# Order on TensorE beside the expert rows: the chain's step first, the group's weighted sums second

## The diff under test

In `tail` of TensorE's program the two lines of the loop over groups change places. The programs of the other engines stay as they are.

```diff
             next(beside[0])
             for phase in range(4):
                 for g in range(STEPS):
+                    next(beside[phase], None)
                     rows(phase, g)
-                    next(beside[phase], None)
                 for _ in beside[phase]:
                     pass
```

## The computation

```python
def peer_ffn(h, w_q, sub_keys, u, v):            # for each chunk of 128 tokens
    q = (xc @ w_q).reshape(128, 8, 2, 128)
    s = einsum('thpd,pnd->thpn', q, sub_keys)
    sv, si = top_k(s, 16)                        # then top 16 of the 16 x 16 sums
    top_s, pos = top_k(cand_s, 16)               # idx: 128 experts for each token
    g = softmax(top_s)
    act = gelu(einsum('td,thkd->thk', xc, u[idx]))
    return einsum('thk,thkd->td', g * act, v[idx])

# second block, layer 0: conv mixer (before the tail), expert layer 0
#               layer 1: diff_attention, expert layer 1
x = layer_norm(ALPHA * x + gate * f, ln_g, ln_b)   # after each
```

## The kernel as it stood

| what | before |
|---|---|
| median of 3 runs | 3071.14 us (3070.72 to 3072.8) |
| profiled execution | 3072.37 us, span 3069.4 us |
| PE busy | 2648.3 us (86%) |
| DVE busy | 1652.1 us (54%) |
| ACT busy | 621.6 us (20%) |
| POOL busy | 714.9 us (23%) |
| DMA | 931.42 MB, mean 303 GB/s |
| first and last gather issued | at 1619.1 and 3038.7 us |

### Profiler output for the unedited kernel

The page is one execution under the profiler, slowest core; times in us unless marked ns, Lnnn a source line. Parts: engine busy times, 40 slices in busy tenths (PEclk is TensorE's granted clock), DMA queues, the critical chain, the costliest instruction groups (busy, mean ns, idle before and its releaser), DMA issues.

```text
span 3069.4 us, 26023 instructions
## 1 busy us (share of the span) xinstructions
PE 2648.3 (86%) x9547; PEld 1623.2 (53%) x9547; DVE 1652.1 (54%) x3314; ACT 621.6 (20%) x1808; POOL 714.9 (23%) x727
## 2 busy tenths in 40 slices
PE   6999979998999788889688977799987999877776
PEld 3874548855884557656555522364533655432222
DVE  3453134514453435554567887635579465884444
ACT  1000210001000110000003333324233352332222
POOL 1110000100110001110103454423345343453432
PEclk7999989998999789899899999999999999999999
DMA  8884517845784417776619999999999999999997
GB/s 285 290 303 147 178 55 234 301 144 168 254 302 153 151 55 271 253 271 219 247 38 400 422 421 420 420 407 419 421 421 403 421 421 421 421 397 423 421 421 319
DMA packets 258773, 931.42 MB, mean 303 GB/s; under 512 B 20765, under 2 KB 121285, under 8 KB 185942
## 3 DMA queue, kind: packets, MB, share of 16 engines
q0 software_dynamic: 111024, 672.84, 54.7%
q1 hardware_dynamic: 147622, 256.92, 23.5%
HBM read 928.65 MB, written 1.05 MB: 303 GB/s over the span
## 4 chain that ended last, share of the span: by engine, by line
PE 55%; DMA 25%; DVE 13%; ACT 3%; issue 2%; POOL 1%; DVEq 0%; POOLq 0%
DMA ring<-in_peer_uv_dram,lamt 19%; PE psW L808 15%; PE psF L760 12%; PE psF L1086 11%; DMA mring<-in_ada_w_dram 4%; DVE ring L2081 3%; PE psW L1156 3%; PE psW L721 3%; PE psW L730 2%; PE psW L741 2%; DVE macc L1683 2%; PE psM L669 1%; DMA mring<-in_tail_w_dram 1%; POOL ring L586 1%; PE psW L1168 1%
## 5 line engine op out<-in xcount | busy, mean ns | idle before, releaser
L1086 PE MATMUL psF<-ring,p_diag 128*128 128x512 f32 x2048 | 966.9, 618 | 228.9 <-ACT p_diag L1443 228.9
L2081 DVE SCALAR_TENSOR_TENSOR ring<-ring,h 128x1024 f32<-128x1024 f32 x512 | 621.7, 1225 | 431.9 <-DMA ring<-in_peer_uv_dram,lamt 428.7
L586 POOL DMA_INDIRECT ring<-in_peer_uv_dram,lamt x512 | 578.5, 1130 | 937.1 <-PE psF L1086 809.8
L1086 PEld LDWEIGHTS psF<-ring,p_diag 128*128 128x128 f32 x2048 | 383.0, 195 | 762.9 <-issue 393.9
L808 PE MATMUL psW<-hT,ring 128*128 128x256 f32 x2560 | 565.1, 382 | 0.0
L808 PEld LDWEIGHTS psW<-hT,ring 128*128 128x128 f32 x2560 | 490.9, 192 | 85.3 <-issue 19.4
L1683 DVE SCALAR_TENSOR_TENSOR macc<-mring,cact,macc 128x512 f32<-128x512 f32 x420 | 315.6, 751 | 78.6 <-DMA mring<-in_ada_w_dram 60.8
L760 PE MATMUL psF<-ring,arena 128*128 128x512 f32 x768 | 335.4, 596 | 12.6 <-DVE arena L2006 11.9
L760 PEld LDWEIGHTS psF<-ring,arena 128*128 128x128 f32 x768 | 146.5, 191 | 199.1 <-issue 182.8
L447 POOL DMA_DIRECT2D mring<-in_cond_w_dram x66 | 50.9, 771 | 824.3 <-DVE macc L1683 622.9
L1436 ACT ACTIVATE small<-small 128x2 f32<-128x2 f32 x256 | 51.9, 203 | 726.9 <-DVE ring L2081 722.8
(11 more groups left out here) (272 smaller groups left out, 1989.6 us busy)
## 6 DMA issues: line engine op xcount, KB each, us to landing
ring<-in_ffn_w_gu_dram SPq DMA_DIRECT2D x88, 1024.0 KB, 7.8
mring<-in_cond_w_dram POOLq DMA_DIRECT2D x66, 1024.0 KB, 6.3
mring<-in_tail_w_dram SPq DMA_DIRECT2D x56, 1024.0 KB
mring<-in_ada_w_dram POOLq DMA_DIRECT2D x48, 1024.0 KB, 6.5
ring<-in_ffn_w_down_dram SPq DMA_DIRECT2D x20, 2048.0 KB, 7.9
ring<-in_gla_w_in_dram SPq DMA_DIRECT2D x6, 2048.0 KB, 8.0
ring<-in_conv_w_in_dram SPq DMA_DIRECT2D x6, 2048.0 KB, 8.0
mring<-in_kv_cond_w_dram POOLq DMA_DIRECT2D x8, 1024.0 KB, 6.8
```

The costliest lines, as they stand in the source:

```text
L586: pool.indirect_dma_start(out=pair(n % PAIRS), out_offset=None, in_=rows, in_offset=bass.IndirectOffsetOnAxis(ap=s_idx[:, c:c + 1], axis=0 ...
L1086: ins = pe.matmul(psF[:, b, f * HALF:(f + 1) * HALF], p_diag[:, n % PAIRS, :], row_v(n % PAIRS)[:, f * HALF:(f + 1) * HALF], start=(i == 0 ...
L2081: dve.scalar_tensor_tensor(row_u(c), row_u(c), 1.0, h[:, b, :], ALU.mult, ALU.mult, accum_out=p_dots[:, c:c + 1]).then_inc(dot_done, 1)
```

## A guess before measuring

The prediction took the DMA engines to bound the kernel in the stretch touched. It added 0.5 to 1 us at each of two phase starts: 3071.1 + 1.5 = 3072.6 us, range 3065 to 3081.

## Timing with the edit

Run time stayed within half a per cent, up by 0.15%.

| | before | after |
|---|---|---|
| median | 3071.14 us (19 runs, 3069.76 to 3075.56) | 3076.3 us (19 runs, 3072.64 to 3083.37) |
| ratio | | 1.0015, 95% interval 1.0008 to 1.0022 |
| profiled execution | 3072.37 us, span 3069.4 us | 3072.64 us, span 3070.9 us |
| PE / DVE / ACT / POOL busy | 2648.3 / 1652.1 / 621.6 / 714.9 us | 2653.4 / 1652.5 / 618.8 / 717.6 us |
| first and last gather issued | 1619.1 and 3038.7 us | 1618.4 and 3040.3 us |

The kernel became slower by 0.15%, 4.6 us by the ratio. The profiled execution after was the shortest of its 19 and that of before lies 1.2 us above its median, so the rows show less than the median's loss: between the first and the last gather lie 1421.9 us, before 1419.6.

A forecast was written before the change was run, and what follows sets the result against it.

The forecast's parts named there:

- What bounds the kernel: Stretch the change touches: DMA engines bound it, almost every 20 us window at 418 to 422 GB/s, DMA share 1.01.
- The sums at the start of the third phase move to 2379.2: Third phase start: transposes put first wait for VectorE's block until 2378.18, so the sums begin 2.2 us later.
- The ring mostly absorbs this: Gather ring of eight pairs, third phase start: mostly absorbs buffers coming free 2 to 6 us later.
- The term: Two phase starts: 0.5 to 1 us added to each, 1.5 us in the forecast sum.
- the dips at the start of the third and fourth phase: Two phase starts where the DMA share was 0.87, 2.6 us of idle DMA in 20 us; taken as what is at stake.
- the likeliest class: Whole kernel: time within 0.2% of before, chance 0.66; faster by over 0.2% 0.13, slower by over 0.2% 0.21.

The follow-up runs named there:

- the worst experiment: The change, with TensorE's chain in the second and third phase one group further ahead, against the kernel before: 3112.88 us, ratio 1.0133.

## Review

### Why the prediction was right, and which step was wrong

**What bounds the kernel: right.** The prediction held that the DMA engines bound the stretch. Call lost time what a stretch is longer than its bytes would take at 421 GB/s, the rate of a full window: before, 10.2 of the 1400 us from 1630 to 3030 are lost, after 12.8, and in the worst experiment 51.2 of 1443 us. The Trainium skill ("DMA: Bandwidth & Descriptors", Measured) has 425 GB/s for a long transfer by one core with its neighbour idle; the full windows here mostly show 418 to 424.

**The main cause.** The chain is TensorE's work beside the gathered rows, one step for each group of two rows, 64 groups in a phase. With its step first, TensorE returns the gather buffers later at the same point of the chain, gathers are issued later (the 193rd of 512 at 2156.19 us instead of 2148.13), and the DMA engines fall below their full rate inside the chain. In the profiled executions the lost time outside the starts of the third and fourth phase goes from 2.9 to 10.1 us (before: 10.2 less 7.3; after: 12.8 less 2.7), above all in the attention of the third phase (0 to 3.6 us) and in groups 4 to 7 of the second (0.7 to 2.9). TensorE itself idles no longer than before, 216.0 us against 219.8: it waits ahead of the sums now and not behind the previous ones. A dose shows the direction: with the chain two groups ahead instead of one the kernel took 3112.88 us, a ratio of 1.0133 (1.0118 to 1.0149), with 51.2 us of lost time and gathers up to 53 us later.

**Two ways to be late.** One is a step that waits for VectorE in the same group; matmuls run in program order, so the sums behind it wait too. The timeline before, at group 25 of the second phase:

```profile
2126.71 3.70 PE L1086 MATMUL psF<-ring,p_diag 128*128 128x512 f32 x8 [2.23 <-ACT p_diag L1443]
2130.25 1.04 PE L1057 MATMUL psW<-ident,h 128*128 128x128 f32 x8
```

and after:

```profile
2129.26 1.97 PE L1057 MATMUL psW<-ident,h 128*128 128x128 f32 x8 [3.69 <-DVE h L2164]
2131.02 5.51 PE L1086 MATMUL psF<-ring,p_diag 128*128 128x512 f32 x8
```

These sums end at 2130.41 before and 2136.53 after, 6.1 us later. The Trainium skill ("TensorE: Matmul & The Clock Gate", The mechanism) has matmuls start and end in strict program order; the trace agrees. The other way, argued from the windows, is the length of the step itself, which a TensorE with hardly a pause can't make good. With half of the chain's products left out on TensorE the lost time of the attention vanished and that behind the transposes stayed; whether the pauses or the shorter steps did that is not shown. With the sums first again at the transposes alone (groups 4, 25 and 33 of the second and third phase) the ratio stayed at 1.0016 (1.0007 to 1.0024; the medians differ by 2.0 us), so the waits at them are not needed for a loss; with the transposes alone first it was 1.0010 (1.0002 to 1.0019), so they are enough for one. How the 4.6 us divide between the two is not settled, since intervals of that size overlap.

**The sums at the start of the third phase move to 2379.2, buffers come free 2 to 6 us later: right.** They began at 2379.54, and those of the next group at 2386.92 instead of 2381.78, 5.1 us later.

**"The ring mostly absorbs this": right in kind, mis-sized, and priced at the wrong places.** Gathers of the second and third phase that came 3.6 us later on average, and 13.3 us at most, left the last one only 1.5 us later in the profiled executions. But the prediction gave the delay 1.5 us and the change cost 4.6 (0.08% to 0.22%). The term was mis-sized because it was looked for at the dips at the start of the third and fourth phase, where the DMA engines already lost time. There the lost time did not grow by 0.5 to 1 us each but fell, from 7.3 to 2.7 us for both. In the fourth phase TensorE has no chain (`iter(())`), so there was no order to change; the start of the second phase, where there is one, was not priced and lost 2.2 us more. The rest of the cost was in stretches that lost little or nothing before: a DMA share of 1.01 says that the engines are busy, not how many buffers lie between that and a lower rate. One fact in the rows should have warned: GpSimd waited up to 13.5 us for a buffer from TensorE, in a ring that by an estimate from 421 GB/s holds 8 times 2.5 us, and a delay of one step comes on top of that. That the time still fell within 0.2%, the likeliest class, owes something to luck: the interval reaches past 0.2%, and the forecast place of the cost was wrong.

**What stays open.** Why the phase starts lost less time afterwards: it differs from 2.7 to 7.3 us among single profiled executions, and no run was made to tell a consequence of the change from chance. Why, in part of the lost time, the DMA engines were busy and still moved fewer bytes.

### What to carry to other kernels

When a kernel is bound by DMA, price a change of order by the time at which buffers come back, stretch by stretch, and not by the busy or idle time of the engine that is reordered: here TensorE's total wait stayed the same and the kernel lost 4.6 us. Look for the cost also where the feeding engine has no pause and the DMA share is full, and not only where there already is a dip; and ask at each dip whether the change touches anything there. A lead of one engine's side work over the others has a price that grows: the first group of lead cost 0.15%, the second brought it to 1.33%. Read bytes and share together: here the rate of a window fell by 6% while its share went from 1.01 to 0.99.

### What the runs showed of the hardware

The wait ahead of the transposes had a price beyond itself. After 3.69 us without work on TensorE the eight transposes took 1.97 us instead of 1.04 and the sums behind them 5.51 instead of 3.70, together 2.7 of the 6.1 us by which these sums end later, and the granted clock of the window from 2125 to 2152 us is 0.87, where it was 1.00 before: part of the window ran at the lower of the two levels, 1.2 GHz. The Trainium skill ("TensorE: Matmul & The Clock Gate", HAM oscillation — how this bites in real kernels) describes such a fall after a wait between groups of matmuls; the trace agrees. The length of the wait alone does not decide it. After 3.42 us at the start of the third phase the transposes took 1.09 and the sums 3.60 us; and in the kernel before, the sums at 2126.71 took 3.70 us after a wait of 2.23 us, but those at 2514.54 took 5.30 after the same wait:

```profile
2514.54 5.30 PE L1086 MATMUL psF<-ring,p_diag 128*128 128x512 f32 x8 [2.23 <-ACT p_diag L1443]
```

The granted clock was 1.00 from 2126 to 2130 us and 0.76 from 2514 to 2521.
